# Retention and merge re-ordered in a two-layer trunk: two modulation jobs moved, squares kept in dead columns, function tables called ahead, transposes moved inside the first pass

## The chip, the cores and the metric

The kernel runs on one core of one Trainium2 chip. Its engines run their own programs side by side: TensorE (PE, with its weight loads PEld), VectorE (DVE), ScalarE (ACT), GpSimd (POOL) and SyncE (SP), which here only issues transfers. They meet through semaphores. The metric is the device time of one execution in microseconds (us), the median of several runs; lower is better.

## The reference

Two layers over 512 tokens of width 1024: 256 latent tokens and 256 context tokens, with the context an un-noised prefix through the same weights. For one layer, cut to what matters:

```
mod   = silu(c) @ w_ada + b_ada                    # modulation: shifts, scales and gates
h     = rms(x) * (1 + scale1) + shift1
z     = h @ w_in                                   # A: 6 heads GQA, N: 4 heads neighbourhood, R: 6 heads retention, and its gate g
o     = concat(attention_A(z), attention_N(z), retention(z))
o     = head_rms(o) * gain;  o_R = o_R * silu(g)   # "merge": per-head RMS over 16 heads of 64
x     = x + gate1 * (o @ w_out)
h     = rms(x) * (1 + scale2) + shift2
x     = x + gate2 * moe(h)                         # 16 experts, top 1 of 4 groups, top 2 experts
```

The output is the final RMS norm of the 256 latent tokens. In the second layer only the latent tokens ask queries.

## The kernel before

Each engine's program is written by hand, in the order in which it is to run; no scheduler reorders it. A `wait_ge` on a semaphore makes that engine stand still, and everything behind it on the engine with it. Tokens lie in four row tiles of 128: tiles 0 and 1 latent, 2 and 3 context. Everything below that says "layer 0" works on four tiles, in layer 1 the part behind the projection works on two.

**Weights** come from HBM in blocks of 2 MB through a ring of six blocks; SP issues the load of a block when the work that used it has counted `w_used`.

**Modulation jobs.** The matrix `w_ada` is cut into 24 jobs of one ring block each, spread through the program so that they fill PE while other stages wait. A job is `ada_parts` (16 matmuls on PE, L609), a copy of their sums into the ring block (ACT or DVE, 128x512), `ada_total` (2 matmuls on PE, L615, which add up the strips and free the block), and `ada_biased` (2 short DVE operations of 2x512). `ada_mm`, `ada_kept` and `ada_ev` count these steps. Jobs 6 to 11 (`ADA_RET`) lie two to each pair of heads in layer 0's retention, with PSUM bank `RET_ADA_BANK` for all; jobs 12 and 13 (`ADA_MERGE[0]`) lie ahead of layer 0's merge and job 21 ahead of layer 1's.

**First pass.** The input projection works in passes over 512 columns of `w_in`, each over 8 chunks `k` of the depth, in a float32 scheme of three matmuls per tile and chunk (high x high, high x low, low x high: L664 to L666). The high and low parts of the weights are made by ACT (`win_rounds`, tile `win_hi`) and DVE (`win_rests`, tile `win_lo`) in a ring of four units. The first pass goes over row tiles 0 and 1 alone, so that tiles 2 and 3 can be normalised beside it: PE transposes rows 2 and 3 in the middle of it (L633), ACT and DVE take the transposed rows out of PSUM with scale and shift (`cols_moved`), ACT rounds them (`cols_rounded`, tile `h_hi`) and DVE keeps the rest (`cols_rest`, tile `h_lo`). The second pass works on rows 2 and 3 and needs both, and its own chunks of `win_hi` and `win_lo` behind them.

**Retention** goes over three pairs of heads. For a pair, ACT makes the decay factors (`decays`, two heads, Exp, L1206 to L1211), DVE makes `tables` and weights the scores with them (`weighted`, L1687), PE multiplies (`output`, L780), ACT copies the result (`kept`, L1216), PE transposes it (L789) and ACT moves it into `z` (`moved`, L1221). `kept` of a pair uses the same PSUM bank that `moved` of the pair before must have emptied. The gate's Silu stands in pair 0 (L1233).

**Merge.** For each row tile ACT squares the merged heads into the tile `T`, which is "transposed" in the trace (three operations, for the three column ranges in `MERGED`); DVE sums the squares per head (`merge_sums`, L1710); ACT takes the root (L1409); DVE multiplies by the reciprocal, the gain and the gate (`merge_row`: L1717 and five operations at L1442); PE transposes the row (L633); ACT and DVE move it back out of PSUM into `T` (`rows_moved`, ACT L1123, DVE L1516), where the output projection reads it (`out_projection`, 32 matmuls a tile in two halves, L822, with the next row's transposes between). As the squares share `T` with the moved rows, DVE waits until all the sums are done before it moves row 0.

## Time and profile before

| what | value |
|---|---|
| time, median of three runs | 1325.2 us (1324.93 to 1328.74) |
| the profiled execution, its own time | 1326.44 us |
| its span, first to last instruction | 1324.6 us |
| mean granted TensorE clock | 0.909 |
| PE busy | 1083.4 us (82%) |
| DVE busy | 515.1 us (39%) |
| ACT busy | 345.6 us (26%) |
| POOL busy | 100.2 us (8%) |
| read from HBM | 321.34 MB |
| the chain of waits that ended last | PE 55%, DMA 22%, DVE 12%, ACT 5%, issue 2% of the span |

The span is what the profiler sees; the program's own time is 1.84 us longer. The granted clock is 1.0 where TensorE runs at 2.4 GHz and 0.5 where it runs at 1.2 GHz. The chain of waits is followed back from the last instruction, at each step to what released it. Rows of the timeline give start and duration in us, engine and line, operation, the output and input tiles with their shapes, the number of like instructions that follow one another in the row, and in brackets the idle time ahead with what ended it.

### The profile page before, as it was taken

Reading aid. Unit: us, or ns where it says so; the run is one execution under the profiler, and the core shown is the slowest. Engines: PE = TensorE matmul, PEld = TensorE weight load, DVE = VectorE, ACT = ScalarE, POOL = GpSimd, SP = SyncE. Lnnn points to the kernel's source line nnn. Section 1 sums busy time; section 2 is a strip of 40 time slices with the busy share of each in tenths; the row PEclk is TensorE's granted clock in tenths of the full one; section 3 lists DMA queues with packets and bytes.
Section 4 is the critical chain, followed back from the end, with each engine's and each line's share of the span. In section 5 each row is a group of like instructions: output and inputs, shape, how many; then the busy total and the mean of one; then the engine's idle time right before and its main releaser. Section 6 shows DMA issues by size and latency. Waiting matters only on the chain.

```text
span 1324.6 us, 14169 instructions
## 1 busy us (share of the span) xinstructions
PE 1083.4 (82%) x5532; PEld 618.6 (47%) x5532; DVE 515.1 (39%) x1066; ACT 345.6 (26%) x677; POOL 100.2 (8%) x160
## 2 busy tenths in 40 slices
PE   2799999977999499999778279999668588889993
PEld 0378785632446255553233168886434233333331
DVE  2543466655555424330000472466544602211122
ACT  2242227563021023330000352336621010000001
POOL 1100004100101210000000200001001110000000
PEclk9899999989996699999899678999868689999997
DMA  9961329029516889999999641009125199999990
GB/s 325 387 190 64 128 69 327 21 101 333 187 50 247 372 308 350 355 349 422 431 428 415 219 182 48 1 3 346 81 95 187 59 405 427 426 426 427 429 386 34
DMA packets 72810, 332.49 MB, mean 251 GB/s; under 512 B 8052, under 2 KB 10131, under 8 KB 60444
## 3 DMA queue, kind: packets, MB, share of 16 engines
q1 hardware_dynamic: 57888, 284.71, 54.8%
q0 software_dynamic: 13984, 43.90, 9.6%
q10 hardware_dynamic: 864, 2.87, 0.6%
q8 instruction: 49, 0.80, 0.3%
q14 instruction: 25, 0.20, 0.0%
HBM read 321.34 MB, written 17.85 MB: 256 GB/s over the span
## 4 chain that ended last, share of the span: by engine, by line
PE 55%; DMA 22%; DVE 12%; ACT 5%; issue 2%; SPq 2%; POOL 0%; DVEq 0%; POOLq 0%; ACTq 0%
DMA sb_ring<-in_w_exp 18%; PE ps L893 15%; PE ps L822 6%; PE ps L664 5%; PE ps L666 5%; PE ps L665 5%; DVE sb_r L1442 3%; SPq L522 2%; PE ps L730 2%; PE ps L702 2%; DVE sb_z L1442 2%; PE ps L609 2%; PE ps L717 2%; DMA sb_ring<-in_w_ada 2%; PE ps L831 1%
## 5 line engine op out<-in xcount | busy, mean ns | idle before, releaser
L893 PE MATMUL ps<-sb_ring,sb_z 128*32 128x512 f32 (+2 forms) x1344 | 281.1, 615 | 35.6 <-DMA sb_ring<-in_w_exp 31.0
L893 PEld LDWEIGHTS ps<-sb_ring,sb_z 128*32 128x32 f32 (+2 forms) x1344 | 105.0, 136 | 195.8 <-issue 195.4
L664 PE MATMUL ps<-sb_win_hi,sb_h_hi 128*128 128x512 f32 (+3 forms) x368 | 143.8, 391 | 19.1 <-DVE sb_win_lo L1442 17.0
L665 PE MATMUL ps<-sb_win_lo,sb_h_hi 128*128 128x512 f32 (+3 forms) x368 | 142.1, 386 | 0.0
L666 PE MATMUL ps<-sb_win_hi,sb_h_lo 128*128 128x512 f32 (+3 forms) x368 | 141.7, 385 | 0.0
L1442 DVE TENSOR_TENSOR sb_win_lo<-sb_ring,sb_win_hi 128x512 fp32r<-128x512 f32 (+1 forms) x112 | 73.0, 671 | 121.1 <-ACT sb_win_hi L1159 121.1
L934 PE MATMUL ps<-sb_ring,sb_r 128*32 128x512 f32 (+1 forms) x576 | 98.0, 626 | 16.9 <-DMA sb_ring<-in_w_exp 15.5
L1159 ACT ACTIVATE sb_win_hi<-sb_ring 128x512 fp32r<-128x512 f32 (+1 forms) x112 | 66.8, 614 | 145.1 <-PE ps L666 145.1
L822 PE MATMUL ps<-sb_ring,sb_transposed 128*128 128x512 f32 x192 | 88.5, 619 | 4.3 <-ACT sb_transposed L1123 2.7
L664 PEld LDWEIGHTS ps<-sb_win_hi,sb_h_hi 128*128 128x128 f32 x368 | 73.3, 199 | 35.9 <-issue 13.8
L1248 ACT ACTIVATE sb_z<-ps 128x512 f32<-128x512 f32 x19 | 11.3, 597 | 267.7 <-PE ps L867 267.7
L1442 DVE TENSOR_TENSOR sb_z<-sb_z,ps 128x512 f32<-128x512 f32 (+2 forms) x21 | 13.6, 647 | 171.5 <-PE ps L893 171.4
L609 PE MATMUL ps<-sb_ring,sb_c_col 128*32 128x512 f32 x384 | 56.1, 704 | 29.0 <-DMA sb_ring<-in_w_ada 28.5
L665 PEld LDWEIGHTS ps<-sb_win_lo,sb_h_hi 128*128 128x128 f32 x368 | 73.7, 200 | 11.3
L666 PEld LDWEIGHTS ps<-sb_win_hi,sb_h_lo 128*128 128x128 f32 x368 | 73.3, 199 | 11.9
L934 PEld LDWEIGHTS ps<-sb_ring,sb_r 128*32 128x32 f32 (+1 forms) x576 | 33.8, 128 | 79.0 <-issue 77.3
L822 PEld LDWEIGHTS ps<-sb_ring,sb_transposed 128*128 128x128 f32 x192 | 37.6, 199 | 50.8 <-issue 46.3
L633 PE MATMUL ps<-sb_constants,sb_r 128*128 128x128 f32 x144 | 26.0, 343 | 42.1 <-DVE sb_r L1487 27.5
L1987 DVE SCALAR_TENSOR_TENSOR sb_z<-ps,sb_r,sb_z 128x512 f32<-128x512 f32 x16 | 12.0, 751 | 106.5 <-PE ps L934 106.5
L633 PEld LDWEIGHTS ps<-sb_constants,sb_r 128*128 128x128 f32 x144 | 22.8, 205 | 50.3 <-DVE sb_r L1487 28.6
L1178 ACT ACTIVATE sb_r<-ps,sb_soft 128x512 f32<-128x512 f32 (+1 forms) x60 | 37.0, 617 | 29.4 <-DVE sb_soft L1627 28.1
L1970 DVE COPY sb_z<-ps 128x512 f32<-128x512 f32 x11 | 7.6, 691 | 93.4 <-PE ps L934 85.3
(221 smaller groups left out, 1331.0 us busy)
## 6 DMA issues: line engine op xcount, KB each, us to landing
sb_ring<-in_w_exp SPq DMA_DIRECT2D x96, 2048.0 KB, 17.6
sb_ring<-in_w_ada SPq DMA_DIRECT2D x24, 2048.0 KB, 16.8
sb_ring<-in_w_in SPq DMA_DIRECT2D x10, 2048.0 KB, 20.4
sb_ring<-in_w_out SPq DMA_DIRECT2D x4, 2048.0 KB, 12.8
y_scratch<-in_zeros POOLq DMA_DIRECT2D x11, 512.0 KB, 15.8
y_scratch<-sb_z POOLq DMA_DIRECT2D x11, 512.0 KB, 10.5
sb_z<-mod_scratch POOLq DMA_DIRECT2D x10, 512.0 KB, 5.2
sb_ring<-in_w_in SPq DMA_DIRECT2D x2, 1536.0 KB, 7.1
```

Source lines behind the costliest of these rows:

```text
L522: sp.dma_start(dst, src).then_inc(full(b)[0], 16)
L609: last = mm(ps[j:j + 32, ada_bank(job), :], c_col[:, k, :], w[:, k, :], start=(k < 4), stop=(k >= 4))
L633: last = tp(ps[:, 2 + 2 * (n % 2) + half, q * P:(q + 1) * P], src[:, 4 * half + q, :], ident)
L664: mm(o, x_hi, w_hi[:, lo:hi], start=(k == 0), stop=False)
L665: mm(o, x_hi, w_lo[:, lo:hi], start=False, stop=False)
L666: last = mm(o, x_lo, w_hi[:, lo:hi], start=False, stop=(k == KD - 1))
L822: last = mm(ps[:, 6 + half, :], T[:, k, t * P:(t + 1) * P], w[:, k, :], start=(k == 0), stop=(k == KD - 1))
L893: last = mm(ps[at, m, :], xgT[n % 2][:, k, at], ring[:, blocks[half] % RING, k * F:(k + 1) * F], start=(k == 0), stop=(k == KD - 1))
L934: last = mm(ps[at, 2 + c, :], act_pair[n % 2][:, k, at], ring[:, blocks[half] % RING, k * D + c * HALF:k * D + (c + 1) * HALF], start=(k = ...
L1159: A(win_hi[:, u % WIN_UNITS, 0:c], ring[:, b % RING, k * c:(k + 1) * c], ACT.Copy).then_inc(win_rounded, 1)
L1178: A(R2[:, 0, (n % 2) * HALF:(n % 2) * HALF + cols], ps[:, SCORE_BANK[n % 4], 0:cols], ACT.Exp, bias=soft[:, 0, n % 8:n % 8 + 1], accum_out ...
L1442: return V.tensor_tensor(o, a, b, op)
```

## The change

Seven edits, all in the order or the place of work; nothing is computed differently.

1. Jobs 10 and 11 leave the retention's third pair in layer 0 and go to its merge, which then has four jobs (10 to 13). The merge's jobs get PSUM banks of their own.
2. The order of the merge. PE: the parts of a job stand ahead of the total of the one before; the last job's total stands behind the transposes of row 0; in layer 0 a wait for the last of the jobs' biased rows stands ahead of the first output projection. ACT, and no longer DVE, keeps the jobs' parts, between squares and roots. DVE does the sums of rows 2 and 3 later, and the biased rows between.
3. The squares go into columns of `z` that are no longer read (`merge_sq`), in four operations a tile, summed in two. `rows_moved` no longer waits for the sums.
4. `table_ready`, an operation on 128x1, calls ScalarE's function table before it is needed: Sqrt in the last pair of retention, Exp behind norm2, Silu behind the router's Exp, Sqrt at the end of layer 1.
5. The gate's Silu moves from pair 0 to pair 1 of retention, behind `decays` of the last pair.
6. In layer 0's first pass PE transposes rows 2 and 3 behind the first of the eight chunks instead of behind the fourth, and ACT and DVE take them out of PSUM between chunks 4 to 6 of the split weights; the rounding and the rests of both rows stand behind chunk 7.
7. In layer 1's first pass both `cols_moved` stand ahead of both `cols_rounded` and `cols_rest`.

```
-ADA_RET = range(6, 12)
-ADA_MERGE = [range(12, 14), range(21, 22)]
+ADA_RET = range(6, 10)
+ADA_MERGE = [range(10, 14), range(21, 22)]
+MERGE_BANK = {10: 0, 11: 1, 12: 4, 13: 5, 21: 1}
...
+        def merge_sq(t):
+
+            return z[:, t, R_K:R_K + 768], z[:, t, A_K:A_K + 256]
...
-                        if i == 0 and k == KD // 2:
+                        if i == 0 and k == (KD // 2 if l else 1):
                             rows_transposed(first + 2)
                             rows_transposed(first + 3)
...
-                for job in ADA_MERGE[l]:
+                jobs = ADA_MERGE[l]
+                for job in jobs:
                     ada_parts(job)
-                if l == 0:
-                    pe.wait_ge(ada_ev, ADA_RET[-1] + 1)
-                for job in ADA_MERGE[l]:
-                    ada_total(job)
+                    if len(jobs) > 1 and job > jobs[0]:
+                        ada_total(job - 1)
                 rows_transposed(ROWS_BEFORE[l, "merge"])
+                ada_total(jobs[-1])
+                if nq > 2:
+                    pe.wait_ge(ada_ev, jobs[-1] + 1)
...
+            def table_ready(function):
+
+                if tables[0]:
+                    act.wait_ge(warmed, tables[0])
+                tables[0] += 1
+                A(warm, eps, function).then_inc(warmed, 1)
...
-                    if pair == 0:
+                    if pair + 2 == N_RH // 2:
                         for t in range(q_tiles(l)):
                             last = A(z[:, t, R_G:], z[:, t, R_G:], ACT.Silu)
...
+                    if pair == N_RH // 2 - 1:
+                        table_ready(ACT.Sqrt)
                     kept(pair)
...
-                win_rounds(l, 0, range(WIN_UNITS, KD))
-                for t in (2, 3):
-                    cols_moved(l, t)
-                    cols_rounded(l, t)
+                if l:
+                    win_rounds(l, 0, range(WIN_UNITS, KD))
+                    cols_moved(l, 2)
+                    cols_moved(l, 3)
+                else:
+                    win_rounds(l, 0, range(4, 5))
+                    cols_moved(l, 2)
+                    win_rounds(l, 0, range(5, 6))
+                    cols_moved(l, 3)
+                    win_rounds(l, 0, range(6, 8))
+                cols_rounded(l, 2)
+                cols_rounded(l, 3)
...
                 merge_row(l, 0)
-                for t in range(1, nq):
-                    merge_sums(l, t)
-                dve.wait_ge(mg_ss, sum(q_tiles(m) for m in range(l)) + nq)
+                merge_sums(l, 1)
                 rows_moved(n, 0)
                 merge_row(l, 1)
-                rows_moved(n + 1, 1)
-                for job in ADA_MERGE[l]:
+                for job in ADA_MERGE[l][:2]:
                     ada_biased(job)
                 if nq > 2:
+                    merge_sums(l, 2)
+                for job in ADA_MERGE[l][2:]:
+                    ada_biased(job)
+                rows_moved(n + 1, 1)
```

How the instructions then stand on three engines at the places that matter. On PE, layer 0, from the modulation jobs behind the retention to the first output projection; before, jobs 12 and 13 (`sb_ring,sb_c_col` are the parts, `2x512` the totals, the 128x128 rows the transposes of row 0):

```order
L609 MATMUL ps<-sb_ring,sb_c_col 32x512 [waits w_full1,ada_ev]
L609 MATMUL ps<-sb_ring,sb_c_col 32x512 x7
L609 MATMUL ps<-sb_ring,sb_c_col 32x512 [waits w_full2,ada_ev]
L609 MATMUL ps<-sb_ring,sb_c_col 32x512 x7
L615 MATMUL ps<-sb_ring,sb_constants 2x512 [waits ada_kept,ada_ev]
L615 MATMUL ps<-sb_ring,sb_constants 2x512 [waits ada_kept]
L633 MATMUL ps<-sb_constants,sb_r 128x128 [waits rowT_dve,rowT_act,row_ready]
L633 MATMUL ps<-sb_constants,sb_r 128x128 x7
L822 MATMUL ps<-sb_ring,sb_transposed 128x512 [waits w_full3,rowT_dve,rowT_act]
```

The same place now, from the total of job 10 on (the parts of 10 and 11 stand ahead of it):

```order
L623 MATMUL ps<-sb_ring,sb_constants 2x512 [waits ada_kept]
L617 MATMUL ps<-sb_ring,sb_c_col 32x512 [waits w_full1,ada_ev]
L617 MATMUL ps<-sb_ring,sb_c_col 32x512 x7
L623 MATMUL ps<-sb_ring,sb_constants 2x512 [waits ada_kept]
L617 MATMUL ps<-sb_ring,sb_c_col 32x512 [waits w_full2,ada_ev]
L617 MATMUL ps<-sb_ring,sb_c_col 32x512 x7
L623 MATMUL ps<-sb_ring,sb_constants 2x512 [waits ada_kept]
L641 MATMUL ps<-sb_constants,sb_r 128x128 [waits rowT_dve,rowT_act,row_ready]
L641 MATMUL ps<-sb_constants,sb_r 128x128 x7
L623 MATMUL ps<-sb_ring,sb_constants 2x512 [waits ada_kept]
L833 MATMUL ps<-sb_ring,sb_transposed 128x512 [waits rowT_dve,w_full3,rowT_act,ada_ev]
```

Three totals and two jobs' parts now stand ahead of row 0's transposes, and the first output projection waits for `ada_ev` besides its rows.

On DVE, layer 0's merge, from the end of `merge_row` of row 0; before:

```order
L1710 TENSOR_REDUCE sb_head_ss<-sb_transposed 128x16 [waits mg_sq] x3
L1516 COPY sb_transposed<-ps 128x4x128 [waits rowT_mm,mg_ss]
L1717 RECIPROCAL sb_head_rstd<-sb_head_rstd 128x16 [waits mg_std,rowT_mm]
```

And now (the five operations at L1499 that follow the reciprocal are `merge_row` of row 1, the pairs of 2x512 the biased rows of jobs 10 and 11, then 12 and 13; the last row is `rows_moved` of row 1):

```order
L1769 TENSOR_REDUCE sb_head_ss<-sb_z 128x12 [waits mg_sq]
L1770 TENSOR_REDUCE sb_head_ss<-sb_z 128x4
L1573 COPY sb_transposed<-ps 128x4x128 [waits rowT_mm]
L1777 RECIPROCAL sb_head_rstd<-sb_head_rstd 128x16 [waits mg_std,rowT_mm]
...
L1499 TENSOR_TENSOR sb_r<-ps,sb_r 2x512 [waits w_used,in_brow0]
L1499 TENSOR_TENSOR sb_r<-ps,sb_r 2x512 [waits w_used,in_brow1]
L1769 TENSOR_REDUCE sb_head_ss<-sb_z 128x12 [waits mg_sq]
L1770 TENSOR_REDUCE sb_head_ss<-sb_z 128x4
L1499 TENSOR_TENSOR sb_r<-ps,sb_r 2x512 [waits w_used,in_brow0]
L1499 TENSOR_TENSOR sb_r<-ps,sb_r 2x512 [waits w_used,in_brow1]
L1573 COPY sb_transposed<-ps 128x4x128 [waits rowT_mm]
```

One row's sums instead of three stand ahead of `rows_moved` of row 0; `merge_row` of row 1, the sums of row 2 and all four jobs' biased rows stand ahead of what releases `ada_ev` 14.

On ACT, layer 0's retention, behind the decays of pair 1 (L1206 to L1211); before, up to the first decay of pair 2:

```order
L1233 ACT_TABLE_LOAD
L1233 ACTIVATE sb_z<-sb_z 128x384 x4
L1240 ACTIVATE sb_ring<-ps 128x512 [waits ada_mm] x2
L1216 ACTIVATE sb_z<-ps 128x4x128 [waits ro_mm]
L1206 ACT_TABLE_LOAD
L1206 ACTIVATE sb_r<-sb_constants,sb_log_decay 128x384 [waits rscore_w]
```

And now, from the end of the decays of pair 2 to the end of the retention (L1243 is `moved`, L1238 `kept`, L1262 a job's parts kept, L1127 `table_ready`):

```order
L1233 ACTIVATE sb_transposed<-sb_constants,sb_log_decay 128x384
L1255 ACT_TABLE_LOAD
L1255 ACTIVATE sb_z<-sb_z 128x384 x4
L1243 ACTIVATE sb_z<-ps 128x4x128 [waits roT_mm]
L1262 ACTIVATE sb_ring<-ps 128x512 [waits ada_mm] x2
L1238 ACTIVATE sb_z<-ps 128x4x128 [waits ro_mm]
L1243 ACTIVATE sb_z<-ps 128x4x128 [waits roT_mm]
L1127 ACT_TABLE_LOAD
L1127 ACTIVATE sb_eps<-sb_eps 128x1
L1238 ACTIVATE sb_z<-ps 128x4x128 [waits ro_mm]
L1243 ACTIVATE sb_z<-ps 128x4x128 [waits roT_mm]
```

One table load (back to Exp) is gone; the Silu and its load stand between the last decays and `moved` of pair 0.

## Rows read from the trace of the kernel before

**Rows 1.** Windows: stretch, us, busy (instructions) of PE, PEld, DVE, ACT, POOL, PEclk, DMA share, GB/s.

```profile
264.00:318.00 54.00, 42.26 (x292) 19.49 (x294) 25.68 (x45) 26.27 (x45) 2.60 (x5) 0.94 0.51 178
318.00:332.00 14.00, 6.88 (x44) 2.50 (x36) 10.46 (x14) 7.67 (x19) 1.61 (x3) 0.79 1.04 380
```

**Rows 2.** Timeline of PE, layer 0's retention and merge.

```profile
285.32 1.87 PE L615 MATMUL ps<-sb_ring,sb_constants 128*2 128x512 f32 x2 [2.70 <-ACT sb_ring L1240]
...
288.86 1.92 PE L609 MATMUL ps<-sb_ring,sb_c_col 128*32 128x512 f32 x16
...
298.95 1.95 PE L780 MATMUL ps<-sb_z 128*64 128x256 f32 x16 [1.19 <-ACT sb_z L1221]
...
332.04 3.78 PE L822 MATMUL ps<-sb_ring,sb_transposed 128*128 128x512 f32 x4 [2.71 <-ACT sb_transposed L1123]
```

**Rows 3.** Timeline of PE, end of layer 0's first pass.

```profile
66.69 1.95 PE L633 MATMUL ps<-sb_constants,sb_z 128*128 128x128 f32 x16
...
71.23 0.39 PE L664 MATMUL ps<-sb_win_hi,sb_h_hi 128*128 128x512 f32 x1
...
73.73 0.39 PE L666 MATMUL ps<-sb_win_hi,sb_h_lo 128*128 128x512 f32 x1
76.37 0.47 PE L664 MATMUL ps<-sb_win_hi,sb_h_hi 128*128 128x512 f32 x1 [2.25 <-DVE sb_win_lo L1442]
...
80.56 0.39 PE L666 MATMUL ps<-sb_win_hi,sb_h_lo 128*128 128x512 f32 x1
```

**Rows 4.** Timeline of DVE at the same place.

```profile
74.39 1.23 DVE L1442 TENSOR_TENSOR sb_h_lo<-sb_r,sb_h_hi 128x1024 fp32r<-128x1024 f32 x1 [1.18 <-ACT sb_h_hi L1142]
```

**Rows 5.** Timeline of PE, two rows' transposes at the start of layer 1.

```profile
754.62 3.68 PE L633 MATMUL ps<-sb_constants,sb_r 128*128 128x128 f32 x16 [22.49 <-DVE sb_r L1487]
```

**Rows 6.** Timeline of ACT, layer 0's retention.

```profile
281.73 1.28 ACT L1233 ACT_TABLE_LOAD   x1
283.02 1.76 ACT L1233 ACTIVATE sb_z<-sb_z 128x384 f32<-128x384 f32 x4
...
291.95 1.28 ACT L1206 ACT_TABLE_LOAD   x1
...
298.23 0.57 ACT L1221 ACTIVATE sb_z<-ps 128x512 f32<-128x512 f32 x1
...
317.54 0.60 ACT L1221 ACTIVATE sb_z<-ps 128x512 f32<-128x512 f32 x1 [1.21 <-PE ps L789]
```

**Rows 7.** Timeline of DVE, layer 0's retention, weighting of pair 1.

```profile
283.32 2.48 DVE L1687 SCALAR_TENSOR_TENSOR sb_z<-ps,sb_r 128x512 f32<-128x512 f32 x4
```

**Rows 8.** Timeline of DVE, layer 0's merge.

```profile
321.87 1.22 DVE L1710 TENSOR_REDUCE sb_head_ss<-sb_transposed 128x16 f32<-128x1024 f32 x1
...
327.23 2.34 DVE L1710 TENSOR_REDUCE sb_head_ss<-sb_transposed 128x16 f32<-128x1024 f32 x2
...
342.99 1.29 DVE L1442 TENSOR_TENSOR sb_r<-ps,sb_r 2x512 f32<-2x512 f32 x2
```

**Rows 9.** Timeline of ACT, layer 1's retention and merge.

```profile
954.18 0.94 ACT L1233 ACTIVATE sb_z<-sb_z 128x384 f32<-128x384 f32 x2
...
975.26 1.28 ACT L1409 ACT_TABLE_LOAD   x1
```

**Rows 10.** Timeline of PE, layer 1's first pass from its second half on.

```profile
788.93 0.30 PE L664 MATMUL ps<-sb_win_hi,sb_h_hi 128*128 128x128 f32 x1 [1.53 <-DVE sb_win_lo L1442]
...
790.61 0.42 PE L666 MATMUL ps<-sb_win_hi,sb_h_lo 128*128 128x128 f32 x1
...
797.66 0.41 PE L666 MATMUL ps<-sb_win_hi,sb_h_lo 128*128 128x128 f32 x1
```

**Rows 11.** Timeline of PE, layer 1's retention and merge.

```profile
962.48 1.98 PE L780 MATMUL ps<-sb_z 128*64 128x256 f32 x8 [3.96 <-ACT sb_z L1221]
...
983.67 9.44 PE L822 MATMUL ps<-sb_ring,sb_transposed 128*128 128x512 f32 x16 [0.90 <-issue]
```

**Rows 12.** Timeline of ACT, ahead of the final norm.

```profile
1306.99 1.28 ACT L1105 ACT_TABLE_LOAD   x1
```

More of the change, by code:

```diff
@@ L602, in ada_parts @@
                     pe.wait_ge(ada_ev, job)
+                elif job in MERGE_BANK:
+                    pe.wait_ge(ada_ev, 10 if job < 14 else job - 1)
                 elif job >= 2:
@@ L797, in retention @@
                         output_transposed(pair - 1)
-                    if l == 0:
+                    more = l == 0 and 2 * pair < len(ADA_RET)
+                    if more:
                         ada_parts(ADA_RET[2 * pair])
@@ L1398, in merge_squares, with merge_std, parts_kept @@
                 def merge_squares(t):
[L1399 to L1407 removed]
+                    first, rest = merge_sq(t)
+                    A(first[:, 0:384], z[:, t, A_Q:A_Q + 384], ACT.Square)
+                    A(first[:, 384:640], z[:, t, N_Q:N_Q + 256], ACT.Square)
+                    A(first[:, 640:768], z[:, t, R_Q:R_Q + 128], ACT.Square)
+                    A(rest, z[:, t, R_Q + 128:R_Q + 384], ACT.Square).then_inc(mg_sq, 1)
+                def merge_std(t):
                     act.wait_ge(mg_ss, merged + t + 1)
                     A(hr[:, t, :], hss[:, t, :], ACT.Sqrt, bias=eps[:], scale=1.0 / HD).then_inc(mg_std, 1)
[L1410 to L1411 removed]
+                def parts_kept(i):
+                    if i < len(ADA_MERGE[l]):
+                        job = ADA_MERGE[l][i]
+                        act.wait_ge(ada_mm, job + 1)
+                        A(ada_partial(job), ps[:, ada_bank(job), :], ACT.Copy).then_inc(ada_kept, 1)
+                merge_squares(0)
+                merge_squares(1)
+                merge_std(0)
+                parts_kept(0)
+                if nq > 2:
+                    merge_squares(2)
+                merge_std(1)
+                parts_kept(1)
+                parts_kept(2)
+                parts_kept(3)
+                rows_moved(ROWS_BEFORE[l, "merge"], 0)
+                if nq > 2:
+                    merge_squares(3)
+                    merge_std(2)
+                rows_moved(ROWS_BEFORE[l, "merge"] + 1, 1)
+                if nq > 2:
+                    merge_std(3)
+                    rows_moved(ROWS_BEFORE[l, "merge"] + 2, 2)
+                    rows_moved(ROWS_BEFORE[l, "merge"] + 3, 3)
                 norm_stat(l, "norm2", 0)
@@ L1414, in _ @@
                 norm(l, "norm2", nq)
+                table_ready(ACT.Exp)
                 act.wait_ge(rt_max, l + 1)
                 A(rtmp[:, 0:nq * N_EXP], rtmp[:, 0:nq * N_EXP], ACT.Exp).then_inc(rt_exp, 1)
+                table_ready(ACT.Silu)
                 for job in [*ADA_ROUTE[l], *ADA_SLOTS[l]]:
@@ L1424, in _ @@
                     overflow(act, l, ov_tile(l), lambda: act.wait_ge(back_x, 4 * TILES[1]))
+                    table_ready(ACT.Sqrt)
             for t in range(LT):
@@ L2148, in _ @@
                 n2 = ROWS_BEFORE[l, "norm2"]
-                for job in ADA_MERGE[l]:
-                    ada_parts_kept(job)
                 merge_sums(l, 0)
```

57 lines of the change are left out of this document (31 added, 26 removed).

## The prediction

> **What bounds the kernel now.** The busy table and the chain of waits come first: PE is busy 82% of the span and makes 55% of the chain, transfers 22%, DVE 12%, ACT 5%. No engine bounds it throughout, so the change has to be read at each place it touches: there I looked for the gaps of PE in its timeline, then at what ACT and DVE did in them, and last at the granted clock. A difference under 0.3% (4.0 us) can't be told from no change by a measurement of this kernel.
>
> The windows show two unlike stretches. In the retention PE is busy 42.26 of 54.00 us at a clock of 0.94; in the merge's first 14.00 us it is busy 6.88, at 0.79, while DVE works 10.46 [rows 1]. The retention is short of nothing but order; the merge is DVE's and ACT's, and PE waits. In the timeline the reader is to see that PE works at half its rate (1.2 GHz) for some microseconds after it has stood: the totals at 285.32 take 1.87 us behind 2.70 idle, but the parts at 288.86 already run at full rate [rows 2]. So a gap costs more than its length.
>
> **First pass of layer 0 (edit 6).** The pass ends near 74.1: twelve matmuls from 71.23 to 73.73 start 0.227 apart (2.50 for 11 steps). The next begins at 76.37 behind 2.25 idle, and twelve matmuls to 80.56 need 4.19, 1.69 more than at full rate [rows 3]. PE waits for `win_lo` of the next pass, and that stands on DVE behind the rest of row 3 at 74.39, 1.23 long [rows 4]. The chain ahead of it begins with the transposes at 66.69. They now come behind the first chunk instead of the fourth. Three chunks of six matmuls at 0.227 (1.37 each) come behind them instead of ahead, so the transposes end about 64.6 and the seven chunks left fill PE to the same 74.1. Walking ACT and DVE in the new order with the old durations, the rests of row 3 end at 73.0 and the first unit of the next pass is ready at 73.7. The gap goes, with 0.4 us to spare: 2.25 + 1.69 = **-3.9**. Should the transposes run at half rate where they now stand (3.68 against 1.95 for 16) [rows 3, 5] and hold the rise of the clock up by another 1.7, only 3.9 - 1.7 - 1.7 = 0.5 is left. Bounds -4.1 to -0.5; I take -3.9, because the first pass has already run for a chunk by then and the rise, not the transposes, is what is late.
>
> **Retention of layer 0 (edits 1, 4, 5).** The chain there ran through two table loads, Silu's at 281.73 and Exp's at 291.95, 1.28 each, and the decays of the third pair stood behind the second; `moved` of pair 0 followed at 298.23 and PE's outputs at 298.95 [rows 2, 6]. With the Silu moved, the decays no longer wait for a table but for DVE's weighting: four products end at 285.80 (0.62 each), one biased row (half of 1.29) and two more products follow: 285.80 + 0.65 + 1.24 = 287.7 [rows 7, 8]. The decays took 291.95 + 1.28 to 298.23 = 5.0, so they end at 292.7; Silu's load and its four operations (3.04) end at 295.75, `moved` at 296.3, and PE starts the outputs at about 296.5, 2.45 earlier. Behind them the jobs 10 and 11 are gone, 2 x (1.92 + 1.87/2) = 5.7 [rows 2]. But PE now stands about 3.0 us ahead of 296.5, the Silu in front of it, and as behind the 2.70 at 285.32, I expect it to resume at half rate: it did 3.6 us (285.32 to 288.86) there, so 1.8 is lost. Together **-6.35** (-2.45 - 5.7 + 1.8), to -8.15 if the clock stays. The last `moved` ends at 318.14 before [rows 6], so at T = 311.8 now. Against half rate there speaks the 1.19 of idle ahead of 298.95, after which 16 outputs took 1.95, full rate [rows 2]; 3.0 is nearer to 2.70.
>
> **Merge of layer 0 (edits 1 to 3).** Before, 318.14 to the first output projection at 332.04: 13.9 [rows 2, 6]. Now from T: four squares, an estimate of 1.3 from 0.47 each for 384 columns [rows 9]; sums 1.3 (1.22 for 1024 columns, in two); root and merge row, 4.14 from the end of one reduction (323.09) to the next at 327.23 [rows 8], to T + 6.75; sums of row 1, to 8.0; its root and the copy of job 11's parts, 0.3 + 0.6, to 8.9. The total of job 11 waits for that copy, because ACT has it behind the root of row 1. PE then does t11, p13, t12 and the transposes: 0.94 + 1.92 + 0.94 + 0.98 = 4.8, to T + 13.7. Row 0 moves (0.6), DVE does merge row 1 (3.8), four biased rows and the sums of row 2 between (1.29 + 1.25 + 1.29): T + 22.0. Only then is `ada_ev` 14 counted, and the first output projection waits for it. PE stood 2.45 us ahead of t11, so half rate for 3.6 us costs another 1.8: T + 23.8. **+9.9**; T + 22.0, **+8.1**, if it stays at full rate. What is late next: nothing, as row 1 is moved by T + 23 and the first projection covers the sums and row 2 as before. The four jobs run wholly in this wait, so the work that left the retention is paid in the merge, on top of DVE's.
>
> So retention and merge together: 311.8 + 23.8 = 335.6 against 332.04, **+3.55**, or -0.1 to +3.6 by the clock. SP's blocks don't move into this: the output weights go into the ring blocks of jobs 8 and 9, freed before T - 5.
>
> **First pass of layer 1 (edit 7).** PE waits 1.53 for `win_lo` up to 788.93, runs 14 steps of 0.12 to 790.61, and from there 33 steps to 797.66 at 0.214, half rate [rows 10]. With both rows moved first, the gap goes: start at 787.4. If the clock falls at the same moment, 24 matmuls are done at 0.12 by 790.4 and 24 at 0.214 take to 795.5, against 797.9: **-2.5**, plus 0.3 as two more start ahead of the fall: -2.8. Bounds -1.5 (the gap alone) and -7.5 (it never falls: 48 x 0.11 end at 792.8, 5.1 earlier, and the next pass gains 2.4).
>
> **Retention of layer 1 (edit 5).** There are no jobs here and DVE sets the decays, so nothing is won by the missing Exp load. But the Silu (0.94) and its load (1.28) now stand between the last decays and `moved` of pair 0, for which PE stood 3.96 before 962.48 [rows 9, 11]: **+2.2**; bounds 0 and +2.3.
>
> **Merge of layer 1.** Sqrt's load at 975.26 stood on the chain [rows 9]: -1.28. Behind it t21 (1.87) stands in front of the projection at 983.67 instead of ahead of the transposes; 0.9 of that was idle already [rows 11], so +1.0, and the squares' extra operation +0.15. PE works 1.87 longer ahead of the projection, whose 16 matmuls took 9.44 at half rate in their greater part: -0.95 if the clock rises that much earlier in it. **-1.1**, bounds 0 and -2. **End:** Sqrt's load at 1306.99 is called earlier [rows 12]: **-1.3**. The Exp and Silu loads around the router lay beside waits already: 0.
>
> **Sum:** -3.9 + 3.55 - 2.8 + 2.2 - 1.1 - 1.3 = **-3.35**. Profiled execution 1326.44 - 3.35 = 1323.1; it lay 1.24 above the median of the runs, so I predict 1325.2 - 3.35 = 1321.85, **1322.0**. The transfers behind are released by the router and by freed blocks, so what is won ahead of them should be carried to the end.
>
> A rule that weighs on edits 4 and 5: the Trainium skill, "ScalarE: Activation LUTs", section "What ACT_TABLE_LOAD costs", says that a switch of table costs its load of about 1283 ns and a drain of about 1380 ns besides. The trace has the load at 1.28 and the next operation at 283.02, the moment the load ends [rows 6]: no drain to see behind it. By the page each switch taken off the path would be worth 1.4 more, and the sum -6.1.
>
> **The rivals.**
> B, the clock stays. The waits of 3.0 and 2.45 leave PE at full rate, or layer 1's first pass keeps it: -1.8 - 1.8, or -4.7. For it: 1.19 of idle left no trace; against: 2.70 did [rows 2]. About -8: 1317. Chance 0.27.
> C, edit 6 gives nothing: the early transposes run at half rate and hold the rise up. -3.35 + 3.4 = +0.1: 1325.3. Against it stands that ACT and DVE begin earlier whatever the clock. Chance 0.13.
> D, slower: PE, emptied of two jobs, stays at 1.2 GHz through retention and merge. T is then about 320 and S, the start of the first projection, T + 26.8, 347: 11.4 later than forecast, 1333. It is slower by 0.3% from S = 343 on, equal at 339. For it: the merge had 0.79 already [rows 1]; against: the clock came back within 3.6 us at 288.86 [rows 2]. Chance 0.12. The Trainium skill, "TensorE: Matmul & The Clock Gate", section "Part 1: The HAM clock gate", says that the low rate is the default and that activity lifts it, which would speak for D wherever PE is emptier.
> E, each switch of tables costs, besides its load, as much again in standing still that the rows don't single out: the two of layer 0's retention and the one at the end gain 1.28 more each and layer 1's retention loses it: -3.35 - 2.6 = -5.9: 1319.3. Chance 0.03; 283.02 speaks against it.
>
> **How the numbers follow.** The forecast (A) has 0.45, in its own range 1319 to 1324.6: the layer-1 pass and the end terms by their bounds. The range 1315.5 to 1328.0 takes in A, C, E and most of B, and leaves D and B's best out. Faster by over 4.0 us: B, E and a third of A, 0.45; slower by as much: D and a little of A, 0.13; the rest 0.42.
>
> **What would show it.** Right, step by step: no idle ahead of layer 0's second pass and full-rate matmuls there; the last `moved` of layer 0's retention near 312 (less what the pass won); about 24 us from it to the first output projection, the wait ended by DVE's biased row; layer 1's second half-pass without the 1.53. The prediction is wrong if the merge takes under 20 us, if the retention's PEclk stays by 0.94 in spite of its gap, or if layer 0's early transposes leave a gap at all.

## The result, and the profile after

The change made the kernel faster: 1314.1 us median (1313.65 to 1317.6, four runs) against 1326.1 for the kernel before (four runs), ratio 0.9919 with a 95% interval of 0.9894 to 0.9944. By the ratio that is 10.7 us, where 3.35 was forecast; the time lies below the range. The profiled execution took 1313.65 us (span 1311.8, clock 0.918).

The table puts the two profiles side by side, each stage from PE's first row in it to PE's first row in the next. The kernel before was profiled a second time, which tells what of a difference is only scatter.

| stage | before | before, again | after | after minus before | forecast |
|---|---|---|---|---|---|
| layer 0, first two passes | 30.25 | 30.34 | 25.90 | -4.35 | -3.9 |
| layer 0, retention and merge to the first output projection | 65.00 | 64.99 | 69.67 | +4.67 | +3.55 |
| from there to layer 1's first pass | 432.02 | 432.68 | 429.66 | -2.36 | 0 |
| layer 1, first pass to its fourth | 59.41 | 59.43 | 50.77 | -8.64 | -2.8 |
| from there to the outputs of layer 1's retention | 139.01 | 140.45 | 141.27 | +2.26 | +2.2 |
| from there to norm 2 of layer 1 | 52.52 | 50.46 | 48.71 | -3.81 | -1.1 |
| from there to the end | 309.60 | 309.19 | 309.22 | -0.38 | -1.3 |

Between the first two rows lie 177.5 to 177.7 us in all three. The two executions of the kernel before agree to 0.1 us in three of the seven stages; in the others they part by 0.4 to 2.1 us. One place of these has two levels: in layer 1 the output matmuls of the last pair run at full rate in some profiles and at half rate in others (19.0 to 19.4 or 20.9 to 21.2 us from the first outputs to the projection, in kernels of either order), so 2.1 of the -3.81 above is not the change's. The two stages of edits 6 and 7 make -13.0, as much as the whole 12.8 us between the two profiles; the other five, where edits 1 to 5 lie, sum to +0.4.

Layer 0's first pass, PE after (answers to [rows 3]): the transposes behind the first chunk, then the start of the third pass. In between no row has an idle time.

```profile
61.78 2.45 PE L641 MATMUL ps<-sb_constants,sb_z 128*128 128x128 f32 x16
...
84.98 0.47 PE L672 MATMUL ps<-sb_win_hi,sb_h_hi 128*128 128x512 f32 x1 [0.30 <-DVE sb_win_lo L1499]
```

The 2.25 ahead of the second pass is gone and so are the half-rate matmuls behind it.

Layer 0's retention, ACT after (answers to [rows 6]; L1262 keeps a job's parts, L1238 is `kept`, L1228 the first decay of pair 2, L1255 the Silu, L1243 `moved`):

```profile
284.05 0.60 ACT L1262 ACTIVATE sb_ring<-ps 128x512 f32<-128x512 f32 x1 [6.39 <-PE ps L617]
284.54 0.59 ACT L1238 ACTIVATE sb_z<-ps 128x512 f32<-128x512 f32 x1
285.02 0.61 ACT L1228 ACTIVATE sb_r<-sb_constants,sb_log_decay 128x384 f32<-128x384 f32 x1
...
290.11 1.28 ACT L1255 ACT_TABLE_LOAD   x1
291.40 1.76 ACT L1255 ACTIVATE sb_z<-sb_z 128x384 f32<-128x384 f32 x4
293.07 0.57 ACT L1243 ACTIVATE sb_z<-ps 128x512 f32<-128x512 f32 x1
...
308.44 0.60 ACT L1243 ACTIVATE sb_z<-ps 128x512 f32<-128x512 f32 x1 [0.74 <-PE ps L797]
```

The decays stand behind the copy of job 7's parts, for which ACT is idle 6.39 us, and not behind a table. DVE's weighting of pair 1, for which the prediction has them wait, had ended 1.7 us before, at 283.33:

```profile
282.04 1.29 DVE L1744 SCALAR_TENSOR_TENSOR sb_z<-ps,sb_r 128x512 f32<-128x512 f32 x2
```

PE in retention and merge (answers to [rows 2]):

```profile
282.06 1.92 PE L617 MATMUL ps<-sb_ring,sb_c_col 128*32 128x512 f32 x16 [1.45 <-DVE sb_r L1499]
...
293.79 2.58 PE L788 MATMUL ps<-sb_z 128*64 128x256 f32 x16 [2.84 <-ACT sb_z L1243]
296.30 1.86 PE L623 MATMUL ps<-sb_ring,sb_constants 128*2 128x512 f32 x2
...
299.22 1.92 PE L617 MATMUL ps<-sb_ring,sb_c_col 128*32 128x512 f32 x16
...
318.11 0.59 PE L623 MATMUL ps<-sb_ring,sb_constants 128*2 128x512 f32 x1 [2.68 <-ACT sb_ring L1445]
...
332.17 4.26 PE L833 MATMUL ps<-sb_ring,sb_transposed 128*128 128x512 f32 x5 [7.44 <-DVE sb_r L1499]
```

The totals at 296.30 take 1.86, half rate; the parts at 299.22 are back at 1.92. Ahead of the first output projection PE waits 7.44 us for DVE's `sb_r`, the last biased row. DVE there (answers to [rows 8]): the reciprocal that begins `merge_row` of row 1, then the biased rows of jobs 10 and 11, and of 12 and 13.

```profile
324.42 0.24 DVE L1777 RECIPROCAL sb_head_rstd<-sb_head_rstd 128x16 f32<-128x16 f32 x1
...
328.20 1.28 DVE L1499 TENSOR_TENSOR sb_r<-ps,sb_r 2x512 f32<-2x512 f32 x2
...
330.82 1.29 DVE L1499 TENSOR_TENSOR sb_r<-ps,sb_r 2x512 f32<-2x512 f32 x2
```

Layer 1's first pass: windows over what the prediction calls its second half (the 48 matmuls of 128 columns on rows 2 and 3) and over the pass behind it (stretch, us, busy and instructions of PE, PEld, DVE, ACT, POOL, granted clock, DMA share, GB/s), first before, then after.

```profile
788.90:798.10 9.20, 9.14 (x48) 8.98 (x48) 6.33 (x10) 4.51 (x8) 0.00 (x0) 0.58 0.00 1
798.40:823.50 25.10, 24.69 (x97) 19.86 (x97) 6.34 (x10) 5.82 (x11) 0.00 (x0) 0.89 0.19 63
```

```profile
784.30:789.80 5.50, 5.50 (x49) 5.39 (x48) 5.46 (x9) 4.99 (x8) 0.00 (x0) 1.00 0.00 1
790.10:812.60 22.50, 22.05 (x97) 17.97 (x97) 6.78 (x11) 5.86 (x11) 0.00 (x0) 1.00 0.22 71
```

The same 48 matmuls at a clock of 0.58 and of 1.00: 3.6 us; the next stretch, 0.89 against 1.00: 2.6 more. Layer 1's retention and merge, PE (answers to [rows 11]): the outputs of pair 1 and the first output projection.

```profile
953.87 1.97 PE L788 MATMUL ps<-sb_z 128*64 128x256 f32 x8 [6.21 <-ACT sb_z L1243]
...
972.92 7.75 PE L833 MATMUL ps<-sb_ring,sb_transposed 128*128 128x512 f32 x16
```

### The profile page after: what moved, and what is told of

Read it like the earlier page. It is cut to its first block, busy times and chain, and to the rows that moved or that the text cites. A ratio compares the mean times of both kernels' runs of the same rounds, so it can differ in the third digit from the quotient of the medians.

```text
span 1311.8 us, 14187 instructions
## 1 busy us (share of the span) xinstructions
PE 1070.8 (82%) x5532; PEld 610.6 (47%) x5532; DVE 512.8 (39%) x1069; ACT 346.4 (26%) x691; POOL 100.2 (8%) x160
## 4 chain that ended last, share of the span: by engine, by line
PE 55%; DMA 22%; DVE 12%; ACT 5%; issue 3%; SPq 2%; POOL 0%; DVEq 0%; POOLq 0%; ACTq 0%
DMA sb_ring<-in_w_exp 19%; PE ps L904 15%; PE ps L833 6%; PE ps L672 5%; PE ps L674 5%; PE ps L673 5%; DVE sb_r L1499 4%; SPq L528 2%; PE ps L738 2%; PE ps L710 2%; DVE sb_z L1499 2%; PE ps L725 2%; DMA sb_ring<-in_w_ada 2%; PE ps L641 1%; PE ps L842 1%
## 5 line engine op out<-in xcount | busy, mean ns | idle before, releaser
L672 PE MATMUL ps<-sb_win_hi,sb_h_hi 128*128 128x512 f32 (+3 forms) x368 | 139.3, 379 | 15.3 <-DVE sb_win_lo L1499 13.2
L673 PE MATMUL ps<-sb_win_lo,sb_h_hi 128*128 128x512 f32 (+3 forms) x368 | 137.8, 375 | 0.0
L674 PE MATMUL ps<-sb_win_hi,sb_h_lo 128*128 128x512 f32 (+3 forms) x368 | 137.8, 374 | 0.0
L1499 DVE TENSOR_TENSOR sb_win_lo<-sb_ring,sb_win_hi 128x512 fp32r<-128x512 f32 (+1 forms) x112 | 72.9, 671 | 112.8 <-ACT sb_win_hi L1181 112.7
L672 PEld LDWEIGHTS ps<-sb_win_hi,sb_h_hi 128*128 128x128 f32 x368 | 70.3, 191 | 30.7 <-issue 14.0
L1499 DVE TENSOR_TENSOR sb_z<-sb_z,ps 128x512 f32<-128x512 f32 (+2 forms) x21 | 13.6, 646 | 169.7 <-PE ps L904 169.6
L673 PEld LDWEIGHTS ps<-sb_win_lo,sb_h_hi 128*128 128x128 f32 x368 | 70.3, 191 | 10.8
L674 PEld LDWEIGHTS ps<-sb_win_hi,sb_h_lo 128*128 128x128 f32 x368 | 70.0, 190 | 11.2
```

Source lines behind the costliest of these rows:

```text
L672: mm(o, x_hi, w_hi[:, lo:hi], start=(k == 0), stop=False)
L673: mm(o, x_hi, w_lo[:, lo:hi], start=False, stop=False)
L674: last = mm(o, x_lo, w_hi[:, lo:hi], start=False, stop=(k == KD - 1))
L1499: return V.tensor_tensor(o, a, b, op)
```

## The experiments

**Single edits, and the kernel before again.** The kernel before unchanged, two kernels with one edit put into it, and the changed kernel with edit 7 undone on ACT and DVE. The diffs show PE's and ACT's part; DVE has the same with `win_rests` and `cols_rest`.

> The kernel before, profiled a second time. Theory: the stretches at 1.2 GHz are tied to the gaps of this program, so layer 1's first pass again falls to half rate within 2 us behind its gap of 1.53 us at about 789 and stays there to about 804, and the span is within 2 us of 1324.6. Rival: the clock's falls are luck from execution to execution; then the same gap leaves full rate behind it in this profile, and the pass ends some 5 us earlier.

> The kernel before with edit 6 alone (layer 0's first pass). Theory: the gap of 2.25 us and the half rate behind it go, and what is won at 85 us is carried to the end: -4.4 us of the time before. Rival: the wins ahead of the weight streams are given back at the transfers: -2 or less.

```
-                        if i == 0 and k == KD // 2:
+                        if i == 0 and k == (KD // 2 if l else 1):
...
+                else:
+                    win_rounds(l, 0, range(4, 5))
+                    cols_moved(l, 2)
+                    win_rounds(l, 0, range(5, 6))
+                    cols_moved(l, 3)
+                    win_rounds(l, 0, range(6, 8))
+                    cols_rounded(l, 2)
+                    cols_rounded(l, 3)
```

> The kernel before with edit 7 alone (layer 1's first pass). Theory: the gap of 1.53 us itself brings on the half rate behind it, so without it the clock stays and the pass and the next gain 7 to 8.6 us: ratio about 0.994. Rival 1, on record as the forecast: the fall comes at its own moment, gain 2.8 us, ratio 0.998. Rival 2: the clock stayed in the changed kernel only because its layer 1 began 2.2 us earlier; then here the gain is 1.5 to 3.

```
                 win_rounds(l, 0, range(WIN_UNITS, KD))
+                if l:
+                    cols_moved(l, 2)
+                    cols_moved(l, 3)
+                    cols_rounded(l, 2)
+                    cols_rounded(l, 3)
+                else:
+                    for t in (2, 3):
+                        cols_moved(l, t)
+                        cols_rounded(l, t)
-                for t in (2, 3):
-                    cols_moved(l, t)
-                    cols_rounded(l, t)
```

> The changed kernel with edit 7 undone. Theory: the gap comes back in layer 1's first pass, the half rate behind it too, and the time rises by 7 to 8.6 us to about 1322. Rival (the shift of layer 1 by 2.2 us kept the clock up): the gap alone comes back, 1.5 us, about 1315.6.

| kernel | median us | ratio to before, 95% interval | layer 0, first two passes | layer 1, first pass to fourth |
|---|---|---|---|---|
| before, again | 1326.35 (one run) | | 30.34 | 59.43 |
| edit 6 alone | 1317.74 | 0.9948 (0.9926 to 0.997) | 26.93 | 59.32 |
| edit 7 alone | 1317.12 | 0.9927 (0.9904 to 0.995) | 30.99 | 50.76 |
| changed, edit 7 undone | 1325.48 | 0.9993 (0.998 to 1.0006) | 26.70 | 57.80 |

The gap and the half rate of layer 1 stood in the same place in the second profile, so they are not luck. Edit 7 alone gives 8.65 us of its stage, as in the changed kernel; without it the changed kernel is no faster than the one before. That the start of layer 1 had shifted by 2.2 us plays no part. Edit 6 alone shows -3.3 in its stage; the rest of its 6.9 us lies in stages that the edit doesn't touch: -2.2 in the two-level stretch of layer 1, and -1.6 in layer 0's retention, where the totals that took 1.87 at half rate [rows 2] took 1.02, behind a gap of 1.65 instead of 2.70. What is left is within the scatter.

**Is it the gap?** Into the changed kernel DVE got spare work (part or all of row 3's rest computed twice in layer 1), which does nothing but make PE wait where the gap had been. The diff has the first; the others have 0:4, or 0:8 and 0:4, or 0:8 twice:

```
                 dve.wait_ge(h_round, NT * l + t + 1)
+                if l and t == 3:
+                    link(tt(h_lo[:, 0:8, t * P:(t + 1) * P], row[:, 0:8, :], h_hi[:, 0:8, t * P:(t + 1) * P].bitcast(F32),
+                       ALU.subtract))
                 tt(h_lo[:, :, t * P:(t + 1) * P], row, h_hi[:, :, t * P:(t + 1) * P].bitcast(F32),
```

> The changed kernel, with one operation of 128x1024 on DVE (the rest of row 3 in layer 1, computed twice) put ahead of the rest of row 3, about 1.25 us, and nothing else: a gap of about 1.2 us comes back ahead of the second half of layer 1's first pass. Theory: the gap and not another part of edit 7 brings on the half rate; the matmuls fall to half rate within 2 us behind it and the time rises by 6 to 8.6 us to about 1321. Rival: edit 7 kept the clock up in another way, and only the 1.2 us come back, about 1315.3.

> The same with an operation of half the size, 128x512, about 0.65 us: a gap of about 0.6 us. Theory: any gap at this place of over half a microsecond costs the half rate too, +6 to 8 us, about 1321. Rival: a short gap costs its own length only, about 1314.7, and the loss is a step that a gap between 0.6 and 1.3 us takes.

> The changed kernel with 128x1024 and 128x512 of spare work on DVE ahead of the rest of row 3 in layer 1: a gap of about 1.9 us, longer than the 1.53 of the kernel before. Theory: the half rate hangs on the length of the gap, and somewhere above 1.2 us it comes; the matmuls fall to half rate behind it and the stretch from the first pass to the fourth grows by 7 to 9 us. Rival: edit 7 keeps the clock up in another way than by closing the gap; the stretch grows by the 1.9 us alone.

> The same with two operations of 128x1024: a gap of about 2.4 us, as long as any seen at this place. Theory (length): half rate behind it, +8 to 10 us in the stretch. Rival: +2.4 us alone.

And two more, one with edit 7 undone on ACT alone, one the kernel without edit 7 a second time:

> The changed kernel with edit 7 undone on ACT alone: DVE still moves both rows first. ACT then rounds row 2 before it moves row 3, and DVE's first rest comes earlier than with the full edit undone. Theory (length of the gap): the gap is between 0 and 1.3 us, and the half rate comes only if it is over 1.2. Rival (the order of ACT's work matters by itself): half rate as in the kernel before, whatever the gap.

> The changed kernel with edit 7 undone, profiled a second time. Theory: a gap of about 1.3 us stands at the edge, so this profile may show full rate behind it. Rival: half rate again, in the same place; then 1.2 us of idle made by spare work and 1.3 us made by the old order differ in more than their length.

In PE's timeline two rows tell each case: the start of the pass's second half with the gap ahead of it, and the first matmul of the next pass, whose duration is 0.47 at full rate and 0.76 or 0.77 at half rate. With 1.25 us of spare work, then with 1.9 and with 2.5:

```profile
787.45 0.30 PE L672 MATMUL ps<-sb_win_hi,sb_h_hi 128*128 128x128 f32 x1 [1.21 <-DVE sb_win_lo L1499]
...
793.30 0.47 PE L672 MATMUL ps<-sb_win_hi,sb_h_hi 128*128 128x512 f32 x1 [0.30 <-DVE sb_win_lo L1499]
```

```profile
786.21 0.30 PE L672 MATMUL ps<-sb_win_hi,sb_h_hi 128*128 128x128 f32 x1 [1.26 <-DVE sb_win_lo L1499]
...
795.58 0.77 PE L672 MATMUL ps<-sb_win_hi,sb_h_hi 128*128 128x512 f32 x1 [0.30 <-DVE sb_win_lo L1499]
```

```profile
785.05 0.30 PE L672 MATMUL ps<-sb_win_hi,sb_h_hi 128*128 128x128 f32 x1 [1.23 <-DVE sb_win_lo L1499]
...
793.93 0.77 PE L672 MATMUL ps<-sb_win_hi,sb_h_hi 128*128 128x512 f32 x1 [0.33 <-DVE sb_win_lo L1499]
```

Edit 7 undone on ACT alone, and undone whole in its two profiles:

```profile
789.42 0.30 PE L672 MATMUL ps<-sb_win_hi,sb_h_hi 128*128 128x128 f32 x1 [0.76 <-DVE sb_win_lo L1500]
...
795.27 0.47 PE L672 MATMUL ps<-sb_win_hi,sb_h_hi 128*128 128x512 f32 x1 [0.30 <-DVE sb_win_lo L1500]
```

```profile
786.47 0.30 PE L672 MATMUL ps<-sb_win_hi,sb_h_hi 128*128 128x128 f32 x1 [1.30 <-DVE sb_win_lo L1500]
...
795.53 0.76 PE L672 MATMUL ps<-sb_win_hi,sb_h_hi 128*128 128x512 f32 x1 [0.30 <-DVE sb_win_lo L1500]
```

```profile
788.44 0.44 PE L672 MATMUL ps<-sb_win_hi,sb_h_hi 128*128 128x128 f32 x1 [2.34 <-DVE sb_win_lo L1500]
...
799.21 0.76 PE L672 MATMUL ps<-sb_win_hi,sb_h_hi 128*128 128x512 f32 x1 [0.30 <-DVE sb_win_lo L1500]
```

| kernel | gap, us | rate behind it | first pass to fourth | median us | ratio to before, 95% interval |
|---|---|---|---|---|---|
| changed | none | full | 50.77 | 1314.1 | 0.9919 (0.9894 to 0.9944) |
| edit 7 undone on ACT alone | 0.76 | full | 51.97 | 1319.12 | 0.9926 (0.9903 to 0.9949) |
| spare work 0.65 | 0.90 | full | 51.49 | 1315.13 | 0.9901 (0.9878 to 0.9924) |
| spare work 1.25 | 1.21 | full | 52.05 | 1319.79 | 0.9917 (0.9885 to 0.9949) |
| spare work 2.5 | 1.23 | half | 57.96 | 1325.14 | 0.9992 (0.9973 to 1.0012) |
| spare work 1.9 | 1.26 | half | 58.98 | 1324.2 | 0.9993 (0.9969 to 1.0018) |
| edit 7 undone | 1.30 | half | 57.80 | 1325.48 | 0.9993 (0.998 to 1.0006) |
| edit 7 undone, again | 2.34 | half | 59.28 | 1325.55 (one run) | |

A gap of 1.23 or 1.26 us made by hand costs the same 7 to 8 us as the one that edit 7 removes, in an order that has the edit; the theory holds, its rival (another virtue of the edit) falls. My expectation for 0.65 and 1.25 us of spare work was too simple: a short gap costs near its own length (0.7 to 1.3 us in the three cases), and the step to half rate came between 1.21 and 1.23. So near to each other, length need not be all that tells them apart: in the one that kept the rate, PE had come back to it 3.4 us after the transposes ahead, in the two others 4.8 and 6.0 us after. Runs that part these two are missing, and the edge stays open. The medians scatter by some 4 us between kernels with the same stage, so the stage decides here.

**The retention and the merge.** Four kernels from the changed one:

> The changed kernel, with the Silu of both layers moved behind the move of pair 0 and the first copy of a job's parts behind it (in layer 1 behind the move). Theory: Silu and its table load (3.0 us in layer 0, 2.26 in layer 1) are the last thing that PE waits for ahead of the outputs of pair 1, so PE's wait of 2.84 us in layer 0 goes, the half rate behind it too (1.8), and layer 1 gives 2.26 back: -7 us against the changed kernel, about 1307. Rival: in layer 0 the weighting on DVE ends last anyway, and only layer 1 gains: -2.3.

```
-                    if pair + 2 == N_RH // 2:
-                        for t in range(q_tiles(l)):
-                            last = A(z[:, t, R_G:], z[:, t, R_G:], ACT.Silu)
-                        last.then_inc(silu_g, 1)
                     if pair:
                         moved(pair - 1)
...
+                        if r == N_RH - 4:
+                            for t in range(q_tiles(l)):
+                                last = A(z[:, t, R_G:], z[:, t, R_G:], ACT.Silu)
+                            last.then_inc(silu_g, 1)
```

> The changed kernel, with the wait for the last biased row moved from ahead of the first output projection to ahead of the transposes of row 1, whose banks it guards. Theory: the 7.44 us in which PE waits at 332.17 are an order's price, not DVE's work: the first half of the projection goes into them and 6 to 7.4 us are won, about 1307. Rival: DVE is the bound of the merge, its next row comes no earlier, and PE waits ahead of the next transposes instead: gain under 3 us.

```
-                if nq > 2:
-                    pe.wait_ge(ada_ev, jobs[-1] + 1)
...
+                def next_row():
+                    if nq > 2 and t == 0:
+                        pe.wait_ge(ada_ev, jobs[-1] + 1)
+                    if t + 1 < nq:
+                        rows_transposed(ROWS_BEFORE[l, "merge"] + t + 1)
...
+                    out_projection(l, t, next_row)
```

> Both of these edits. Theory: the two places are apart and their gains add: -13 to -14 us against the changed kernel, about 1301. Rival: the retention's gain is lost at the merge, as no gain there is kept if DVE and ACT bound it: no better than the later wait alone.

> The changed kernel with edit 1 undone: jobs 10 and 11 back in the third pair of the retention, 12 and 13 in the merge. Theory: in the merge each job costs PE's parts and total and DVE's biased row ahead of the first projection, on top of a chain that is DVE's; the retention pays 5.7 us for the two jobs and the merge gets back about 9: -3 us, about 1311. Rival: the place of the jobs makes no difference, within 1 us of 1314.

```
-ADA_RET = range(6, 10)
-ADA_MERGE = [range(10, 14), range(21, 22)]
+ADA_RET = range(6, 12)
+ADA_MERGE = [range(12, 14), range(21, 22)]
...
```

| kernel | retention to first projection | median us | ratio to before, 95% interval |
|---|---|---|---|
| changed | 69.67 | 1314.1 | 0.9919 (0.9894 to 0.9944) |
| Silu later | 63.56 | 1310.11 | 0.9882 (0.9842 to 0.9923) |
| wait later | 60.47 | 1303.76 | 0.984 (0.9801 to 0.9879) |
| both | 56.06 | 1301.23 | 0.9825 (0.9785 to 0.9864) |
| jobs 10 and 11 back | 67.71 | 1314.55 | 0.9917 (0.9891 to 0.9943) |

Seven more profiles with the changed kernel's order in this stretch (those of edit 7 undone and of the gaps) took 66.4 to 67.9, so 69.67 is the slow end of that order. Most of the difference is the clock behind the Silu's gap. In the changed kernel and in the one with jobs 10 and 11 back, PE fell to half rate behind it; in the seven, and in the kernel with the later wait, the same gap of 2.83 or 2.84 us left full rate, as here with 1.25 us of spare work in layer 1:

```profile
294.94 1.95 PE L788 MATMUL ps<-sb_z 128*64 128x256 f32 x16 [2.83 <-ACT sb_z L1243]
```

So the length of a gap does not by itself say what follows it. Against 67.8 the Silu's place is worth 4 us and the wait's 7. In the kernel with the later Silu, PE has no gap ahead of the outputs of pair 1 (the 16 at 291.95), and full rate:

```profile
290.09 1.92 PE L617 MATMUL ps<-sb_ring,sb_c_col 128*32 128x512 f32 x16
291.95 1.95 PE L788 MATMUL ps<-sb_z 128*64 128x256 f32 x16
293.82 1.02 PE L623 MATMUL ps<-sb_ring,sb_constants 128*2 128x512 f32 x2
```

With the later wait the first half of the projection fills the 7.44 us, and row 1's transposes come with no wait but 0.42 of issue:

```profile
324.08 7.13 PE L833 MATMUL ps<-sb_ring,sb_transposed 128*128 128x512 f32 x16
331.63 1.13 PE L641 MATMUL ps<-sb_constants,sb_r 128*128 128x128 f32 x8 [0.42 <-issue]
```

The two add. In layer 1 the later Silu gave its 2.25 us back (139.05 to the outputs, 139.01 before). Edit 1 by itself is worth nothing in the time, with the jobs in either place (1314.55 against 1314.1). In the stage 67.71 stands against the 69.67 that had half rate at the same place; 2 us between one profile of each are not enough to tell.

A fifth kernel has both edits and one more:

> The kernel with both later edits (Silu behind the move of pair 0, the wait ahead of row 1's transposes), and ACT's copy of job 11's parts ahead of the root of row 1. Theory: PE's wait of 2.68 us ahead of job 11's total is that copy queued behind a root whose sums DVE has not done, so the first output projection of layer 0 starts 2.2 to 2.7 us earlier than in the kernel with both edits and the time falls to about 1298.7. Rival: row 0 comes from DVE no earlier and the transposes wait for it: gain under 0.5 us.

```
+                parts_kept(1)
                 merge_std(1)
-                parts_kept(1)
                 parts_kept(2)
```

It is the fastest here: 1298.43 us, ratio 0.9802 (0.9776 to 0.9828), the stage 54.20. The wait of 2.68 is gone, but the stage gained 1.9 and not 2.2 to 2.7: PE now works without a pause from job 10's total to the projection. The windows of the stretch, the kernel before and this one:

```profile
267.00:332.00 65.00, 46.98 (x308) 20.07 (x308) 34.06 (x56) 31.50 (x59) 4.21 (x8) 0.90 0.64 226
```

```profile
263.50:317.70 54.20, 45.11 (x309) 20.86 (x309) 29.13 (x52) 30.89 (x62) 3.17 (x6) 0.94 0.60 211
```

**The tables.**

> The kernel before with edit 4 alone: the function tables are called early, the Silu stays in pair 0. Theory: Sqrt's load at the end of the program and the one in layer 1's merge leave the chain, each worth its 1.28 us: -2.6 us, ratio 0.998, and no place without a Silu or a Sqrt gains. Rival: a switch of tables costs as much again in standing still: -5 us.

The median was 1326.78, ratio 1.0008 (0.9987 to 1.0028): no gain. Two rows say why. In the last pair of layer 0's retention, ACT (L1250 keeps job 11's parts, L1226 is `kept`):

```profile
315.62 0.60 ACT L1250 ACTIVATE sb_ring<-ps 128x512 f32<-128x512 f32 x1 [5.10 <-PE ps L610]
316.24 1.28 ACT L1115 ACT_TABLE_LOAD   x1
317.53 0.20 ACT L1115 ACTIVATE sb_eps<-sb_eps 128x1 f32<-128x1 f32 x1
317.64 0.58 ACT L1226 ACTIVATE sb_z<-ps 128x512 f32<-128x512 f32 x1
```

Called there, the load stands ahead of `kept`, for which PE waits; the stage took 66.07 against 65.00. And in layer 1's merge of the kernel before, the load at 975.26 [rows 9] ran beside DVE's sums, which end at 976.25:

```profile
975.04 1.21 DVE L1710 TENSOR_REDUCE sb_head_ss<-sb_transposed 128x16 f32<-128x1024 f32 x1
```

So it delayed the root by 0.3 us only, and PE's wait ahead of the transposes fell from 4.60 to 4.33.

## Why the prediction was wrong, step by step

- **Layer 1's first pass, the step that failed.** The prediction took the case that the clock "falls at the same moment" with or without the gap, -2.8. It did not fall at all, -8.64: the full rate behind a closed gap, which the text had as a bound (-7.5) and half of rival B, was the answer, and a gap of 1.23 or 1.26 us put back by hand brings the half rate back. None of the three signs of being wrong that the prediction names looks at this clock. The hint was at hand in the row that the text read for the retention: 2.70 of idle and then half rate [rows 2]. I let the fall stand as a moment of its own because only one gap of this length was in view. The second part of the miss is the gap's length: 1.53 was what was left of it because PE was late. In the second profile of the kernel without edit 7, and in that of edit 6 alone, the same old order left 2.34 and 2.31; in all of them PE's second half begins 10.48 us after the transposes ahead, whenever PE was ready for it. Closing it was worth 2.4 in the changed kernel. So -7.5 was not the bound that it was said to be.
- **Layer 0's first pass.** -3.9 forecast, -4.35 in the profile, and -3.3 to -4.6 over the kernels with edit 6. The mechanism is right, the gap goes entirely. The transposes took 2.45 here and 3.48 in the kernel of edit 6 alone, part of the half rate, and cost just that much more (26.93 against 25.90 in the stage). No gap came back: rival C's premise held in part and its conclusion fell.
- **Layer 0's retention, mis-sized by 1.8.** The decays of the last pair were to start when DVE's weighting ended, 287.7; they started at 285.02, which is 289.56 when the 4.54 us won ahead are added back. What gates them is ACT's own queue: the copy of job 7's parts and `kept` of pair 0 stand ahead of them, and job 7's parts on PE had waited for job 6's biased row (1.45 at 282.06). I counted what the decays wait for by semaphore and left out what stands ahead of them on the engine. So the last `moved` ended at 309.04, 313.6 in the old frame, against 311.8. Half rate behind the Silu's gap came in this profile as forecast (2.84 of idle, totals 1.86), but that was luck: in the eight profiles that kept full rate behind the same gap, as rival B has it, the last `moved` ended at 312.0 in the old frame, near the forecast because the late decays and the kept rate cancel.
- **Layer 0's merge.** T + 23.8 forecast, T + 23.1 measured (309.04 to 332.17); PE waited for the two rows named, 2.68 and 7.44. Right; in the seven other profiles of this order it was 21.4 to 23.0, least where PE kept full rate behind the 2.68, which the text had at 22.0. Rival D fell: PE was back at full rate at 299.22, and the stretch's clock was 0.88 against 0.90.
- **Layer 1's retention.** +2.2 forecast, +2.26 measured. Right, and the later Silu took it back. Rival E falls with it: a drain beside the load would have shown here. The Trainium skill, "ScalarE: Activation LUTs", section "What ACT_TABLE_LOAD costs", adds a drain of about 1380 ns to each switch. The trace doesn't agree: here the Silu starts at 291.40, 0.01 after the load has ended, and the load and the two operations of layer 1 make 2.22 of the 2.26.
- **Layer 1's merge.** -1.1 forecast; -1.75 measured against the second profile of the kernel before, which has the same level in the two-level stretch (in the changed kernel without edit 7, -0.2 to the projection and -1.7 from there to norm 2). The sum is near, its parts are not: the load was worth 0.3 and not 1.28, since it lay beside DVE's sums, and the gain came from the projection, whose first 16 matmuls took 7.75 instead of 9.44 and which PE now enters out of job 21's total without a pause.
- **The end.** The load at 1306.99 is gone, -1.3 there, but the expert stream ahead of it gave 0.9 back: -0.38 from norm 2 of layer 1. The claim that gains are carried rigidly holds only within such scatter.

Between the two profiles 12.8 us were won, 9.4 more than forecast. Layer 1's first pass makes 5.8 of it; 2.4 lie between layer 0's first projection and layer 1, a stretch for which the forecast had 0 and that took 428.5 to 434.8 over all the kernels, so no cause is shown for them, and 2.7 in layer 1's merge, of which 2.1 are the two-level stretch. The other stages together took 1.5 back.

## What to carry to other kernels

A gap of TensorE is to be priced by what it does to the clock behind it, not by its length: in layer 1's first pass 1.21 us cost 1.3 and 1.23 us cost 7, and ahead of the outputs in layer 0 2.83 us left full rate in eight profiles out of ten. Such a gap is best closed, and its price given as two values. When an operation is moved on a queue, its start is set by what stands ahead of it on that queue as much as by its semaphore. A wait that guards a buffer belongs ahead of the instruction that uses the buffer: moved by one instruction group, it was worth 7 us here.
